# First 512 features' modulation multiplied as rows, with VectorE's half added by a product

## The chip, the core and the metric

One core of one Trainium2 chip runs the whole program. The metric is the device time of one execution in microseconds (us), the median of the runs shown. TensorE multiplies, ScalarE and VectorE do the elementwise work, GpSimd helps them, and SyncE issues most of the DMA transfers. Each engine takes its own instructions in order; semaphores tie them together.

## The reference, cut to what matters

The program is a transformer block: a mixer and a mixture of experts, both on 1024 tokens of 1024 features, in float32. Only its first step is touched: the condition `c` makes a shift and a scale per feature, and the normalised input is modulated with them.

```python
cond = jax.nn.silu(c)                                  # 1 x 1024
ada = (cond @ w_ada[l] + b_ada[l])[:, None, :]         # 1 x 6144
sh1, sc1, gt1, sh2, sc2, gt2 = jnp.split(ada, 6, axis=-1)
hn = rms_norm(h, g_pre_mix[l]) * (1.0 + sc1) + sh1     # 1024 x 1024
proj = hn @ w_in[l]
...
```

## The kernel before

**Pieces.** `w_ada` (1024 x 6144) is read in twelve pieces of 512 columns. Pieces 0 and 1 make the shift, pieces 2 and 3 the scale of the first and the last 512 features; the other eight are wanted later. A piece comes in two halves of 1 MB: half 0 holds the rows k = 0 to 3 (of 128 each), half 1 the rows k = 4 to 7. Pieces 0, 1 and from 4 on land in `adab`, 2 and 3 in `adab2` (the trace calls both `adab`).

**The first 512 features.** Pieces 2 and 0 are shared by two engines. TensorE multiplies half 0 in `straight`: the stationary operand is a 128x128 block of the piece, the moving one a single column of the condition (`small[:, 8 + k]`), so that the 512 results stand as four columns of PSUM bank 6. VectorE multiplies half 1 in `half_piece`: four steps add row blocks times the condition's entry into `acc0`, 128 partial sums for each feature. TensorE adds these up in `columns`, with a block of `acc0` as stationary operand and a column of `ones` as moving one. VectorE then adds the two results and `b_ada` and forms shift and scale (lines 1417 to 1423). Each product of f32 operands is two weight loads and two matmul records in the trace; a transpose is one.

**What stands around it.** SyncE loads x, then piece 2, half 0 of piece 0, chunk 0 of w_in (128 columns, two transfers), half 1 of piece 0, chunk 1, and pieces 3 and 1. ScalarE squares tokens, multiplies four tiles of `xt` by their norms, rounds chunks 0 and 1 of w_in into `wh` (`round_chunk`), and then waits for the modulation. VectorE runs `half_piece(2)`, four tiles of `xt`, `chunk_low(0)` (which makes `wl` from chunk 0 and its rounded form), `half_piece(0)`, `chunk_low(1)`, and the additions. TensorE turns three blocks of `xt` (`turn_xn`, twelve transposes) between `straight` and `columns`.

**After it.** For each of 16 blocks ScalarE writes scale times x plus shift from PSUM into `val4` and rounds it into `hnh`, VectorE writes the rest into `hnl`, and TensorE multiplies both by the first two chunks of w_in, then turns the next block. Between the blocks VectorE also works through pieces 3 and 1. Everything later, chunk after chunk of products and then the experts, follows on these.

**Semaphores.** `s_vecT` counts TensorE's steps, `s_acc` VectorE's finished sums, `s_cond` ScalarE's, `s_modc` says that shift and scale are there. SyncE's load of piece 4 waits for `s_vecT` before it writes over piece 0.

Of the kernel before, what the change touches and what calls it, by code (L numbers as in the profile page):

```python
# [18 lines left out]
F32 = mybir.dt.float32  # L19
# [3 lines left out]
ALU = mybir.AluOpType  # L23
ACT = mybir.ActivationFunctionType
AX = mybir.AxisListType

P = 128
# [4 lines left out]
HALF = 512  # L32
# [52 lines left out]
def build(nc, x, c, w_ada, b_ada, g_pre_mix, g_post_mix, w_in, lb_logits, hg_norm_g, pool_w, pool_scale,  # L85
          w_bhg, w_bpool, w_gate, b_gate, w_out, g_pre_ffn, g_post_ffn, w_rg, b_rg, w_re, b_re,
          w_eg, w_eu, w_ed, out):
    with ExitStack() as ctx:
        def at(name, shape, dt, kb):
            return nc.alloc_sbuf_tensor_at(name, shape, dt, offset=int(kb * KB))  # L90
# [8 lines left out]
        o = -(-nc.sbuf_base // KB)  # L99
        ident = at("ident", [P, P], F32, o + 0)  # L100
        ones = at("ones", [P, P], F32, o + 0.5)
        mask = at("mask", [P, 7, 64], I32, o + 1)
        cols = at("cols", [P, N_VEC], F32, o + 2.75)
        small = at("small", [P, 192], F32, o + 3)
        valr = at("valr", [P, 2, HALF], F32, o + 4)
        win2 = at("win2", [P, S], F32, o + 4)
        rowr = at("rowr", [1, HALF], F32, o + 8)
        hnh = at("hnh", [P, KC, S], F32R, o + 10)
        hnl = at("hnl", [P, KC, S], F32R, o + 42)
        raw = at("raw", [P, 2, KC, P], F32, o + 74)  # L110
# [5 lines left out]
        adab = at("adab", [P, 4, 4, HALF], F32, o + 130)  # L116
        adab2 = at("adab2", [P, 4, 4, HALF], F32, o + 42)
        acc0 = at("acc0", [P, 4, HALF], F32, o + 162)
# [104 lines left out]
        A = [ctx.enter_context(nc.psum_tensor(f"bank{k}", [P, HALF], F32)) for k in range(8)]  # L223
# [29 lines left out]
        Z = {n: sem(n) for n in names}  # L253
# [35 lines left out]
        def _(sp):  # L289
# [3 lines left out]
            def ada_half(piece, k):  # L293
                slot = 2 * (piece % 2)
                src = adav[:, 4 * k:4 * k + 4, bass.ts(piece, HALF)]
                if piece == 3:
                    sp.dma_start(adab2[:, slot + k], src).then_inc(s_ada[6], 16)
                elif piece == 2:
                    sp.dma_start(adab2[:, slot + k], src).then_inc(s_ada[4 + k], 16)
                else:  # L300
                    sp.dma_start(adab[:, slot + k], src).then_inc(s_ada[slot + k], 16)

            def ada(piece):
                for k in range(2):
                    if piece == 4:
                        sp.wait_ge(Z["s_vecT"], 2)
                    elif piece > 4:

                        sp.wait_ge(Z["s_acc"], 4 if piece == 5 else piece - 1)
                    ada_half(piece, k)  # L310
# [8 lines left out]
            def chunk_of(view, cn, slot, col, wait=True):  # L319
                chunk(cn, slot, view[:, 0:4, bass.ts(col, P)], view[:, 4:8, bass.ts(col, P)], wait)  # L320

            ada_half(2, 0)
            ada_half(2, 1)
            ada_half(0, 0)
            chunk_of(winv, 0, 0, W_IN_ORDER[0], False)
            ada_half(0, 1)
            chunk_of(winv, 1, 1, W_IN_ORDER[0] + 1, False)
            for piece in (3, 1):
                ada_half(piece, 0)
# [164 lines left out]
        def _(act):  # L494
# [38 lines left out]
            for t in range(4):  # L533
                do(xt[:, t], xt[:, t], ACT.Copy, scale=small[:, 48 + t:49 + t]).then_inc(Z["s_xs"], 1)

            def round_chunk(cn, slot, per_slot):

                act.wait_ge(Z[f"s_raw{slot}"], 32 * per_slot)
                if not (isinstance(cn, int) and cn < 2):
                    act.wait_ge(Z["s_mm"], cn - 1)  # L540
                do(wh[:, slot], raw[:, slot], ACT.Copy).then_inc(Z["s_hi"], 1)

            round_chunk(0, 0, 1)
            round_chunk(1, 1, 1)

            for n, (hf, k) in enumerate(BLOCKS):
                act.wait_ge(Z["s_modc"], 1 + k // 4)
                act.wait_ge(Z["s_xT"], n + 1)
                if n >= 4:
                    act.wait_ge(Z["s_hnv"], n - 3)  # L550
                do(val4[:, n % 4], A[XB[n % 3]][:, :], ACT.Identity, scale=small[:, 104 + k:105 + k],
                   bias=small[:, 72 + k:73 + k]).then_inc(Z["s_val"], 1)
                act.wait_ge(Z["s_val"], n + 1)
                do(hnh[:, k, bass.ts(hf, HALF)], val4[:, n % 4], ACT.Copy).then_inc(Z["s_hh"], 1)
                if n == 10:
                    act.wait_ge(Z["s_raw0"], 64)
                    do(wh2[:], raw[:, 0], ACT.Copy).then_inc(Z["s_hi"], 1)
# [322 lines left out]
        def _(pe):  # L880
            def mm(dst, l, r, start, stop, **kw):
                return nc.tensor.matmul(dst, l, r, start=start, stop=stop, **kw)  # L882
# [11 lines left out]
                    last = nc.tensor.transpose(A[XB[n % 3]][:, q * P:(q + 1) * P], xt[:, 4 * hf + q, k * P:(k + 1) * P], ident[:, :])  # L894
                last.then_inc(Z["s_xT"], 1)

            def straight(col, src):
                for j in range(4):
                    for k in range(4):
                        mm(A[6][:, col + j:col + j + 1], src[:, k, j * P:(j + 1) * P], small[:, 8 + k:9 + k], k == 0, k == 3)  # L900

            def columns(col, piece):
                for j in range(4):
                    last = mm(A[6][:, col + j:col + j + 1], acc0[:, piece, j * P:(j + 1) * P], ones[:, 0:1], True, True)
                return last

            pe.wait_ge(Z["s_cond"], 1)
            pe.wait_ge(s_ada[4], 16)
            straight(8, adab2[:, 0])
            pe.wait_ge(s_ada[0], 16)  # L910
            straight(0, adab[:, 0])
            pe.wait_ge(Z["s_cols"], 1)
            pe.wait_ge(Z["s_xs"], 4)
            for n in range(3):
                turn_xn(n)
            pe.wait_ge(Z["s_acc"], 1)
            pe.wait_ge(Z["s_const"], 2)
            columns(24, 2)
            pe.wait_ge(Z["s_acc"], 2)
            columns(16, 0).then_inc(Z["s_vecT"], 1)  # L920

            def modulation_late():

# [271 lines left out]
                    mm(A[7][:, 0:3 * P], onesb[:], iota3[:], True, True)  # L1195

            table(0, NA)
            pe.wait_ge(Z["s_vecT"], 4)
            keep_busy(14)
            turn_h(NT - 1)  # L1200
            keep_busy(4)
# [118 lines left out]
        def _(dve):  # L1320
# [94 lines left out]
            chunk_low(1, wh[:, 1], wl[:, 1])  # L1415

            sh, sc_ = small[:, 72:76], small[:, 104:108]
            dve.wait_ge(Z["s_vecT"], 2)
            own.link(V.tensor_tensor(sc_, A[6][:, 8:12], cols[:, C_BADA + 8:C_BADA + 12], ALU.add))
            own.link(V.tensor_tensor(sh, A[6][:, 0:4], cols[:, C_BADA:C_BADA + 4], ALU.add))  # L1420
            own.link(V.tensor_tensor(sc_, A[6][:, 24:28], sc_, ALU.add))
            own.link(V.tensor_tensor(sh, A[6][:, 16:20], sh, ALU.add))
            V.scalar_tensor_tensor(sc_, sc_, 1.0, cols[:, C_GPRE:C_GPRE + 4], ALU.add, ALU.mult).then_inc(Z["s_modc"], 1)

            def modulation_late():

                sh, sc_ = small[:, 76:80], small[:, 108:112]
                dve.wait_ge(Z["s_vecT"], 3)
                own.link(V.tensor_tensor(sc_, A[6][:, 12:16], cols[:, C_BADA + 12:C_BADA + 16], ALU.add))
                own.link(V.tensor_tensor(sh, A[6][:, 4:8], cols[:, C_BADA + 4:C_BADA + 8], ALU.add))  # L1430
                V.scalar_tensor_tensor(sc_, sc_, 1.0, cols[:, C_GPRE + 4:C_GPRE + 8], ALU.add, ALU.mult).then_inc(Z["s_modc"], 1)
# [239 lines left out]
            ramp = iotaC[:, 0:EG]  # L1671
            own.link(V.tensor_copy(small[:, 160:168], small[:, 148:156]))
            own.link(V.tensor_scalar(small[:, 160:168], small[:, 160:168], small[:, 148:149], None, ALU.subtract))
            dve.wait_ge(Z["s_vecT"], 4)
            own.link(V.tensor_tensor(brow[:], A[7][:, 0:G + E], brow[:], ALU.add))
            V.tensor_tensor(wr[:], wr[:], cols2[:, 0].unsqueeze(2).to_broadcast([P, KC, G + E]), ALU.mult).then_inc(Z["s_modc"], 1)

# [418 lines left out]
```

## Time and profile before

| | |
|---|---|
| median of 3 runs | 1426.2 us (1426.15 to 1426.63) |
| the profiled execution | 1425.32 us, its span 1423.6 us |
| TensorE busy | 1323.8 us, 93% of the span |
| VectorE busy | 988.0 us, 69% |
| ScalarE busy | 780.5 us, 55% |
| GpSimd busy | 237.8 us, 17% |
| moved by DMA | 346 MB, mean 243 GB/s |

A TensorE that is busy for 93% of the span says that little can be gained off it. It does not say what holds the first 36 us, in which not one of the large products runs. For that one reads the chain of waits in order of time, then the durations of single instructions in that stretch.

In the rows below PE is TensorE's matmul, PEld its weight load, DVE VectorE, ACT ScalarE, SP SyncE (SPq its queue of transfers). L882 is the line of the helper through which all matmuls go, so its rows are told apart by what they read: `bank<-small,adab` is `straight`, `bank<-ones,acc` is `columns`, `bank<-ident,xt` is `turn_xn`, `bank<-hnh,wh` one of the large products, and `bank<-acc,ones` a sum that the later pieces 4 to 11 use, with one stationary column and 512 moving ones.

### The profile page before, as it was taken

What the parts mean: (1) busy time and instruction counts of PE and PEld (TensorE: products, weight loads), DVE (VectorE), ACT (ScalarE), POOL (GpSimd) and SP (SyncE); (2) the same over time, 40 slices, a digit from 0 to 9 for tenths busy, and PEclk for the clock granted to TensorE, in tenths of its full rate; (3) what the DMA queues carried; (4) which work ended last, traced back from release to release, by engine and by line L of the source; (5) the groups of instructions that cost most, each with busy time, mean ns of one, the idle gap of its engine ahead of it and who ended that gap; (6) DMA issues with size and microseconds to landing.
All of it is one profiled execution on the core that took longest, in us unless ns stands there. A gap on an engine that the chain in (4) does not pass through costs nothing.

```text
span 1423.6 us, 19448 instructions
## 1 busy us (share of the span) xinstructions
PE 1323.8 (93%) x6491; PEld 1101.4 (77%) x6491; DVE 988.0 (69%) x1266; ACT 780.5 (55%) x924; POOL 237.8 (17%) x157
## 2 busy tenths in 40 slices
PE   5899999989999998999999799999999999999950
PEld 5777786878888887787887588888888888888840
DVE  5687780035655665446658798888888888888957
ACT  4621134244444443534323487778888887777833
POOL 0022222111111110343000111111111111112014
PEclk9999999999999999999999899999999999999985
DMA  9446322222222223554354799999999999999959
GB/s 376 172 148 222 119 52 70 93 70 74 71 66 66 66 66 125 186 212 152 119 192 175 249 354 409 410 410 410 410 410 410 410 410 410 410 410 410 410 190 293
DMA packets 196036, 346.03 MB, mean 243 GB/s; under 512 B 12359, under 2 KB 62599, under 8 KB 195997
## 3 DMA queue, kind: packets, MB, share of 16 engines
q1 hardware_dynamic: 179840, 287.25, 54.5%
q0 software_dynamic: 7776, 28.32, 5.7%
q10 hardware_dynamic: 8380, 29.97, 5.2%
q8 instruction: 22, 0.36, 0.1%
q14 instruction: 18, 0.14, 0.0%
HBM read 303.54 MB, written 41.96 MB: 243 GB/s over the span
## 4 chain that ended last, share of the span: by engine, by line
PE 88%; DVE 6%; ACT 3%; DMA 1%; issue 1%; POOL 0%; SPq 0%; ACTq 0%; DVEq 0%
PE bank L882 83%; PE bank L1215 2%; PE bank L1240 1%; DVE el L1857 1%; DMA adab<-in_w_ada_dram 1%; ACT gt L498 1%; DVE yo L1949 1%; DVE acc L1358 1%; DMA Y<-y_d,dest 0%; PE bank L1127 0%; DVE ov L1542 0%; PE bank L894 0%; DVE yo L1932 0%; DVE hnl L1437 0%; POOL Y L2056 0%
## 5 line engine op out<-in xcount | busy, mean ns | idle before, releaser
L1857 DVE TENSOR_TENSOR el<-raw,eh 128x2048 fp32r<-128x2048 f32 x192 | 432.3, 2285 | 50.9 <-ACT eh L498 50.6
L498 ACT ACTIVATE eh<-raw 128x2048 fp32r<-128x2048 f32 x192 | 361.6, 1913 | 52.0 <-DMA raw<-in_w_exp_up_dram 40.6
L882 PE MATMUL bank<-hnh,wh 128*128 128x512 f32 x576 | 231.6, 402 | 5.0 <-DVE hnl L1437 4.5
L882 PE MATMUL bank<-hnh,wl 128*128 128x512 f32 x576 | 228.9, 397 | 0.0
L882 PE MATMUL bank<-hnl,wh 128*128 128x512 f32 x576 | 228.0, 396 | 0.0
L882 PE MATMUL bank<-eh,xTh 128*128 128x512 f32 x512 | 206.5, 403 | 1.4 <-DVE xTl L1861 1.4
L882 PE MATMUL bank<-el,xTh 128*128 128x512 f32 x512 | 200.4, 391 | 0.0
L1984 POOL TENSOR_TENSOR wl<-raw,wh 128x1024 fp32r<-128x1024 f32 x41 | 102.8, 2508 | 481.8 <-ACT wh L498 481.8
L882 PE MATMUL bank<-eh,xTl 128*128 128x512 f32 x512 | 159.1, 392 | 0.0
L882 PEld LDWEIGHTS bank<-hnh,wh 128*128 128x128 f32 x576 | 109.1, 189 | 33.9 <-issue 10.5
L882 PEld LDWEIGHTS bank<-hnh,wl 128*128 128x128 f32 x576 | 109.0, 189 | 21.4
L882 PEld LDWEIGHTS bank<-hnl,wh 128*128 128x128 f32 x576 | 109.1, 189 | 20.8 <-issue 0.2
L882 PEld LDWEIGHTS bank<-eh,xTl 128*128 128x128 f32 x512 | 96.7, 189 | 20.9
L882 PEld LDWEIGHTS bank<-eh,xTh 128*128 128x128 f32 x512 | 96.9, 189 | 20.4 <-DVE xTl L1861 1.8
L882 PEld LDWEIGHTS bank<-el,xTh 128*128 128x128 f32 x512 | 96.9, 189 | 18.2
L2033 POOL COPY idxc<-idxt 128x1 int32 x30 | 39.9, 1331 | 407.6 <-PE bank L1215 407.6
L882 PE MATMUL bank<-eh,aTh 128*128 128x512 f32 x256 | 99.7, 389 | 1.7 <-DVE aTl L1870 1.7
L882 PE MATMUL bank<-eh,aTl 128*128 128x512 f32 x256 | 99.8, 390 | 0.0
L882 PE MATMUL bank<-el,aTh 128*128 128x512 f32 x256 | 99.6, 389 | 0.0
L498 ACT ACTIVATE Ee<-Dd 128x512 f32<-128x512 f32 x64 | 39.4, 629 | 53.5 <-DVE Dd L1560 27.1
L1579 DVE COPY_PREDICATED Sc<-mask,bank 128x256 f32<-128x256 int32 x56 | 29.4, 526 | 51.7 <-PE bank L882 51.0
L1358 DVE SCALAR_TENSOR_TENSOR acc<-adab,small,acc 128x512 f32<-128x512 f32 x60 | 61.4, 1023 | 1.9
(285 smaller groups left out, 2065.5 us busy)
## 6 DMA issues: line engine op xcount, KB each, us to landing
raw<-in_w_exp_gate_dram SPq DMA_DIRECT2D x64, 1024.0 KB, 12.6
raw<-in_w_exp_up_dram SPq DMA_DIRECT2D x64, 1024.0 KB, 13.1
raw<-in_w_exp_down_dram SPq DMA_DIRECT2D x64, 1024.0 KB, 11.9
adab<-in_w_ada_dram SPq DMA_DIRECT2D x24, 1024.0 KB, 7.3
y_d<-yy ACTq DMA_DIRECT2D x32, 512.0 KB, 6.0
raw<-in_w_in_dram SPq DMA_DIRECT2D x40, 256.0 KB, 6.0
spill<-gt ACTq DMA_DIRECT2D x20, 512.0 KB, 2.6
raw<-in_w_gate_dram SPq DMA_DIRECT2D x32, 256.0 KB, 4.9
```

The costliest lines, as they stand in the source:

```text
L498: return nc.scalar.activation(out_, in_, f, **kw)
L882: return nc.tensor.matmul(dst, l, r, start=start, stop=stop, **kw)
L1215: last = nc.tensor.transpose(A[4][:, k * P:k * P + BLK], xg[0:BLK, b].rearrange("p (n k) -> p k n", k=KC)[:, 4 * q + k], ident[0:BLK, 0:BLK])
L1240: last = nc.tensor.transpose(A[5][:, k * P:k * P + BLK], aa[0:BLK, b].rearrange("p (n k) -> p k n", k=FF // P)[:, k], ident[0:BLK, 0:BLK])
L1358: own.link(V.scalar_tensor_tensor(dst, row, sc_, dst, ALU.mult, ALU.add))
L1579: V.copy_predicated(dst, mask[:, k - 1].rearrange("p (n b) -> p n b", b=h).unsqueeze(1).to_broadcast([P, H, 64 // h, h]), A[4 + k % 2][:, ...
L1857: V.tensor_tensor(el[:, slot], raw6[slot], eh[:, HOME[slot]].bitcast(F32), ALU.subtract).then_inc(Z["s_plo"], 1)
L1949: return V.scalar_tensor_tensor(yo[:, t], yo[:, t], yrs[:, t:t + 1], rows[:, 3], ALU.mult, ALU.mult)
L1984: PL.tensor_tensor(wl[:, b], raw[:, b], wh[:, b].bitcast(F32), ALU.subtract).then_inc(Z["s_lo"], 1)
L2033: PL.tensor_copy(idxc[0:BLK, b], idxt[0:BLK, col]).then_inc(Z["s_idx"], 1)
```

## The change

TensorE's part of pieces 2 and 0 is now multiplied the other way round. `mod_sum` has a column of the condition as stationary operand and streams the 512 columns of the piece past it, so that the result is a row in bank 0 or 1. `mod_rest` adds VectorE's half to that row, with a column of `ones` as stationary operand and `acc0` as moving one. ScalarE copies the finished row to `rowm` (`mod_row`), and `mod_columns` turns it into four columns of bank 6 with four products whose contraction is over a single partition. VectorE has two additions fewer. SyncE issues half 1 of piece 0 ahead of chunk 0. The counts of `s_vecT` move accordingly.

```diff
@@ sync
-                        sp.wait_ge(Z["s_vecT"], 2)
+                        sp.wait_ge(Z["s_vecT"], 3)
...
             ada_half(0, 0)
+            ada_half(0, 1)
             chunk_of(winv, 0, 0, W_IN_ORDER[0], False)
-            ada_half(0, 1)
             chunk_of(winv, 1, 1, W_IN_ORDER[0] + 1, False)
@@ scalar
+            def mod_row(n):
+
+                act.wait_ge(Z["s_vecT"], 2 + n)
+                do(rowm[0:1, n], A[n][0:1, :], ACT.Copy).then_inc(Z["s_cond"], 1)
+
+            mod_row(0)
+
...
             round_chunk(0, 0, 1)
             round_chunk(1, 1, 1)
 
+            mod_row(1)
@@ tensor
-            def straight(col, src):
+            def mod_sum(n, src):
+
+                for k in range(4):
+                    mm(A[n][0:1, :], small[:, 8 + k:9 + k], src[:, k, :], k == 0, False)
+
+            def mod_rest(n, piece):
+                mm(A[n][0:1, :], ones[:, 0:1], acc0[:, piece], False, True).then_inc(Z["s_vecT"], 1)
+
+            def mod_columns(n, col):
+
+                pe.wait_ge(Z["s_cond"], 3 + n)
                 for j in range(4):
-                    for k in range(4):
-                        mm(A[6][:, col + j:col + j + 1], src[:, k, j * P:(j + 1) * P], small[:, 8 + k:9 + k], k == 0, k == 3)
+                    last = mm(A[6][:, col + j:col + j + 1], rowm[0:1, n, j * P:(j + 1) * P], ones[0:1, 0:1], True, True)
+                return last
...
-            straight(8, adab2[:, 0])
+            mod_sum(0, adab2[:, 0])
+            pe.wait_ge(Z["s_acc"], 1)
+            pe.wait_ge(Z["s_const"], 2)
+            mod_rest(0, 2)
             pe.wait_ge(s_ada[0], 16)
-            straight(0, adab[:, 0])
+            mod_sum(1, adab[:, 0])
+            mod_columns(0, 8)
             pe.wait_ge(Z["s_cols"], 1)
             pe.wait_ge(Z["s_xs"], 4)
             for n in range(3):
                 turn_xn(n)
-            pe.wait_ge(Z["s_acc"], 1)
-            pe.wait_ge(Z["s_const"], 2)
-            columns(24, 2)
             pe.wait_ge(Z["s_acc"], 2)
-            columns(16, 0).then_inc(Z["s_vecT"], 1)
+            mod_rest(1, 0)
+            mod_columns(1, 0).then_inc(Z["s_vecT"], 1)
@@ vector
-            dve.wait_ge(Z["s_vecT"], 2)
+            dve.wait_ge(Z["s_vecT"], 4)
             own.link(V.tensor_tensor(sc_, A[6][:, 8:12], cols[:, C_BADA + 8:C_BADA + 12], ALU.add))
             own.link(V.tensor_tensor(sh, A[6][:, 0:4], cols[:, C_BADA:C_BADA + 4], ALU.add))
-            own.link(V.tensor_tensor(sc_, A[6][:, 24:28], sc_, ALU.add))
-            own.link(V.tensor_tensor(sh, A[6][:, 16:20], sh, ALU.add))
```

On TensorE, from the start of the modulation to the first large products, there stood before (`adab_66` is `adab2`, `acc_67` is `acc0`; in brackets the semaphores waited for):

```order
L882 MATMUL bank<-small,adab_66 128x1 [waits s_ada4,s_cond,s_const]
L882 MATMUL bank<-small,adab_66 128x1 x15
L882 MATMUL bank<-small,adab 128x1 [waits s_ada0]
L882 MATMUL bank<-small,adab 128x1 x15
L894 MATMUL bank<-ident,xt 128x128 [waits s_xs,s_cols]
L894 MATMUL bank<-ident,xt 128x128 x11
L882 MATMUL bank<-ones,acc_67 128x1 [waits s_const,s_acc]
L882 MATMUL bank<-ones,acc_67 128x1 x3
L882 MATMUL bank<-ones,acc_67 128x1 [waits s_acc]
L882 MATMUL bank<-ones,acc_67 128x1 x3
```

In the same place there stands now (`adab_67` is `adab2`, `acc_68` is `acc0`):

```order
L891 MATMUL bank<-adab_67,small 1x512 [waits s_ada4,s_cond,s_const]
L891 MATMUL bank<-adab_67,small 1x512 x3
L891 MATMUL bank<-acc_68,ones 1x512 [waits s_const,s_acc]
L891 MATMUL bank<-adab,small 1x512 [waits s_ada0]
L891 MATMUL bank<-adab,small 1x512 x3
L891 MATMUL bank<-ones,rowm 128x1 [waits s_cond]
L891 MATMUL bank<-ones,rowm 128x1 x3
L903 MATMUL bank<-ident,xt 128x128 [waits s_xs,s_cols]
L903 MATMUL bank<-ident,xt 128x128 x11
L891 MATMUL bank<-acc_68,ones 1x512 [waits s_acc]
L891 MATMUL bank<-ones,rowm 128x1 [waits s_cond]
L891 MATMUL bank<-ones,rowm 128x1 x3
```

The first sum of VectorE's is now waited for ahead of the second piece's products, the transposes stand behind the first row's columns, and behind them only the second row's last product and its columns are left.

On SyncE, from piece 2 to pieces 3, there stood before:

```order
L299 DMA adab_66<-in_w_ada_dram 128x4x512 x2
L301 DMA adab<-in_w_ada_dram 128x4x512
L316 DMA raw<-in_w_in_dram 128x4x128
L317 DMA raw<-in_w_in_dram 128x4x128
L301 DMA adab<-in_w_ada_dram 128x4x512
L316 DMA raw<-in_w_in_dram 128x4x128
L317 DMA raw<-in_w_in_dram 128x4x128
L297 DMA adab_66<-in_w_ada_dram 128x4x512 x2
```

In the same place there stands now:

```order
L300 DMA adab_67<-in_w_ada_dram 128x4x512 x2
L302 DMA adab<-in_w_ada_dram 128x4x512 x2
L317 DMA raw<-in_w_in_dram 128x4x128
L318 DMA raw<-in_w_in_dram 128x4x128
L317 DMA raw<-in_w_in_dram 128x4x128
L318 DMA raw<-in_w_in_dram 128x4x128
L298 DMA adab_67<-in_w_ada_dram 128x4x512 x2
```

Both halves of piece 0 come first, and both chunks of w_in behind them.

On ScalarE, from the scaling of `xt` to the first block, there stood before:

```order
L498 ACTIVATE xt<-xt,small 128x1024 [waits s_scaled]
L498 ACTIVATE xt<-xt,small 128x1024 x3
L498 ACTIVATE wh<-raw 128x1024 [waits s_raw0]
L498 ACTIVATE wh<-raw 128x1024 [waits s_raw1]
L498 ACTIVATE val_69<-bank,small 128x512 [waits s_xT,s_modc]
```

In the same place there stands now:

```order
L499 ACTIVATE xt<-xt,small 128x1024 [waits s_scaled]
L499 ACTIVATE xt<-xt,small 128x1024 x3
L499 ACTIVATE rowm<-bank 1x512 [waits s_vecT]
L499 ACTIVATE wh<-raw 128x1024 [waits s_raw0]
L499 ACTIVATE wh<-raw 128x1024 [waits s_raw1]
L499 ACTIVATE rowm<-bank 1x512 [waits s_vecT]
L499 ACTIVATE val_70<-bank,small 128x512 [waits s_xT,s_modc]
```

The first row's copy stands ahead of both rounded chunks, the second's behind them.

## Rows read from the trace of the kernel before

**Rows 1.** The page: the chain that ended last, by line.
```profile
PE bank L882 83%; PE bank L1215 2%; PE bank L1240 1%; DVE el L1857 1%; DMA adab<-in_w_ada_dram 1%; ACT gt L498 1%; DVE yo L1949 1%; DVE acc L1358 1%; DMA Y<-y_d,dest 0%; PE bank L1127 0%; DVE ov L1542 0%; PE bank L894 0%; DVE yo L1932 0%; DVE hnl L1437 0%; POOL Y L2056 0%
```

**Rows 2.** The chain in order of time, 4 to 37 us: start, us, what.
```profile
4.65 12.13 DMA adab<-in_w_ada_dram
...
16.92 13.78 PE bank L882 x64
30.71 2.66 PE bank L894 x12
33.37 1.76 PE bank L882 x16
...
35.15 0.17 DVE small L1419
...
36.13 0.79 ACT val L498
```

**Rows 3.** The timeline of TensorE at 52 and 83 us: start, us, instruction, idle before.
```profile
52.33 0.50 PE L882 MATMUL bank<-hnh,wh 128*128 128x512 f32 x1 [0.27 <-DVE hnl L1437]
...
83.28 1.02 PE L882 MATMUL bank<-acc,ones 128*1 128x512 f32 x2
```

**Rows 4.** Stretches: PE, PEld, DVE, ACT, POOL busy us, granted clock, DMA share, GB/s.
```profile
16.80:30.50 13.70, 13.58 (x64) 13.61 (x65) 11.48 (x22) 7.85 (x8) 0.00 (x0) 1.00 1.07 394
...
35.20:38.40 3.20, 0.00 (x0) 0.00 (x0) 1.55 (x7) 2.21 (x4) 0.00 (x0) 0.75 1.10 380
38.40:43.20 4.80, 4.76 (x13) 3.89 (x14) 4.62 (x8) 2.67 (x5) 0.00 (x0) 0.50 1.05 400
43.20:50.00 6.80, 6.80 (x39) 5.59 (x37) 6.60 (x10) 4.77 (x7) 0.00 (x0) 0.97 0.24 73
```

**Rows 5.** Instructions by tile: ns min/median/max, first and last start.
```profile
L882 PEld LDWEIGHTS bank<-small,adab x64: 288/333/333, 16.9 to 30.3; 128*128 128x128 f32 x64
...
L882 PEld LDWEIGHTS bank<-ones,acc x16: 192/192/337, 32.9 to 34.8; 128*128 128x128 f32 x16
...
L894 PEld LDWEIGHTS bank<-ident,xt x12: 224/230/370, 30.4 to 32.7; 128*128 128x128 f32 x12
...
L894 PEld LDWEIGHTS bank<-ident,xt x20: 139/141/144, 43.9 to 51.7; 128*128 128x128 f32 x20
...
L882 PE MATMUL bank<-acc,ones x16: 591/592/592, 83.3 to 168.1; 128*1 128x512 f32 x16
...
L1471 DVE TENSOR_TENSOR rowr<-bank,valr x8: 678/679/680, 84.3 to 168.7; 1x512 f32<-1x512 f32 x8
```

**Rows 6.** The timeline of VectorE and ScalarE, 19 to 38 us: start, us, instruction.
```profile
20.67 2.33 DVE L1374 SCALAR_TENSOR_TENSOR acc<-adab,small,acc 128x512 f32<-128x512 f32 x3
...
26.70 0.48 DVE L1372 TENSOR_SCALAR acc<-adab,small 128x512 f32<-128x512 f32 x1
27.22 2.33 DVE L1374 SCALAR_TENSOR_TENSOR acc<-adab,small,acc 128x512 f32<-128x512 f32 x3
...
20.15 4.27 ACT L498 ACTIVATE xt<-xt,small 128x1024 f32<-128x1024 f32 x4 [1.38 <-DVE small L1389]
24.33 1.04 ACT L498 ACTIVATE wh<-raw 128x1024 fp32r<-128x1024 f32 x1
```

**Rows 7.** SyncE's issues (start, us), and their median us to landing, in the same order.
```profile
6.65 4.58 SPq L301 DMA_DIRECT2D adab<-in_w_ada_dram  x1
...
13.69 2.44 SPq L317 DMA_DIRECT2D raw<-in_w_in_dram  x1
16.17 2.45 SPq L301 DMA_DIRECT2D adab<-in_w_ada_dram  x1
...
adab<-in_w_ada_dram SPq DMA_DIRECT2D x1, 1024.0 KB, 15.3
...
raw<-in_w_in_dram SPq DMA_DIRECT2D x1, 256.0 KB, 9.7
...
adab<-in_w_ada_dram SPq DMA_DIRECT2D x1, 1024.0 KB, 9.8
```

More of the change, by code:

```diff
@@ L107, in build @@
         rowr = at("rowr", [1, HALF], F32, o + 8)
+        rowm = at("rowm", [1, 2, HALF], F32, o + 176)
         hnh = at("hnh", [P, KC, S], F32R, o + 10)
@@ L1197, in _ @@
             table(0, NA)
-            pe.wait_ge(Z["s_vecT"], 4)
+            pe.wait_ge(Z["s_vecT"], 6)
             keep_busy(14)
@@ L1427, in modulation_late @@
                 sh, sc_ = small[:, 76:80], small[:, 108:112]
-                dve.wait_ge(Z["s_vecT"], 3)
+                dve.wait_ge(Z["s_vecT"], 5)
                 own.link(V.tensor_tensor(sc_, A[6][:, 12:16], cols[:, C_BADA + 12:C_BADA + 16], ALU.add))
@@ L1673, in _ @@
             own.link(V.tensor_scalar(small[:, 160:168], small[:, 160:168], small[:, 148:149], None, ALU.subtract))
-            dve.wait_ge(Z["s_vecT"], 4)
+            dve.wait_ge(Z["s_vecT"], 6)
             own.link(V.tensor_tensor(brow[:], A[7][:, 0:G + E], brow[:], ALU.add))
```

## The prediction

> **What bounds the kernel now.** I read the page first: TensorE's products of line 882 are 83% of the chain that ended last [rows 1], so almost all of the span is TensorE streaming. The change touches only what lies ahead of that stream, so I went to the chain in order of time [rows 2]. It starts with the first megabyte of w_ada, which lands at 16.78. Then TensorE has it without a break: 64 records of `straight` to 30.70, twelve transposes to 33.37, 16 records of `columns` to 35.13. Five small additions on VectorE follow (35.15 to 36.11) and at 36.13 ScalarE starts on the first block of `val4`. That start is the number to forecast, since all later work follows it.
>
> From there VectorE sets the pace: the chain goes through it until TensorE takes over at 52.33, having waited only 0.27 us for it there [rows 3], and it is busy for 4.62 of 4.80 us and 6.60 of 6.80 us from 38.4 to 50 [rows 4]. So an earlier start at 36.13 moves the rest one for one, and a TensorE that is faster in the first blocks brings nothing.
>
> **Which level TensorE's clock has.** The clock column reads 1.00 (2.4 GHz) from 16.8 to 30.5 [rows 4]. The durations say otherwise: loading 128 columns of f32 takes 333 ns in `straight` and 192 ns in `columns` for the same shape, and the transposes' loads take 230 ns ahead of `columns` and 141 ns later [rows 5]. So `straight` and the transposes ran at the low level (1.2 GHz) and `columns` at the high one; I go by the durations, and read the column only where the level has changed since. Then the engine did nothing from 35.2 to 38.4, the mean fell to 0.75, and the first wide products ran at 0.50 until 43.2 [rows 4]. What stood before the rises was a stretch of transposes, or of wide products; 13.58 busy us of loads with one moving column did not raise it [rows 4, 5].
>
> The Trainium skill ("TensorE: Matmul & The Clock Gate", Part 1) says that the default is the low level and that being busy releases it; by this `straight` would have been released, which its 333 ns deny. Taken at its word it would make the first rival below impossible.
>
> **The change part by part.**
>
> *TensorE's products.* `straight` was 16 products per piece, each two records, 64 in 13.78 us for two pieces: 0.215 us a record, and one must think of them as weight loads. `mod_sum` is 4 products per piece, 8 records, each streaming 512 columns past a stationary column. That form stands in the trace, from `acc1`: two records in 1.02 us from the first start to the last end [rows 3], at the high level. One alone lasts 0.592, so the step is 1.02 - 0.592 = 0.43 us, and at the low level twice that, 0.86. A piece is 8 x 0.43 = 3.4 us or 8 x 0.86 = 6.9 us; the old form at the low level was 6.9. So the products get cheaper only by way of the clock. I take it that the wide stream raises it, as wide products did by 43.2, and that it is up a few us after 16.92. Then `mod_sum(0)` ends about 22.8, `mod_rest(0)` waits for VectorE's sum until 23.0 (20.67 + 2.33 [rows 6]) and ends at 24.1; `mod_sum(1)` to 27.5; `mod_columns(0)` by `columns`' rate (16 records in 1.76) 0.9 us to 28.4; twelve transposes at 0.11 us (half of 2.66/12) to 29.7. By itself TensorE would be 3.7 us ahead of the 33.37 of before.
>
> *SyncE's order.* The second half of piece 0 now goes ahead of chunk 0 of w_in. The queues are full there (DMA share 1.07 [rows 4]), so bytes land in order. Before: the first half of piece 0 lands at 6.65 + 15.3 = 21.95, chunk 0 at 13.69 + 9.7 = 23.39, the second half at 16.17 + 9.8 = 25.97 [rows 7]. Exchanged, the second half lands at 21.95 + 2.58 = 24.53 and chunk 0 at 25.97. The second half did not hold anyone: VectorE got to it at 26.70, after chunk 0's low part. Chunk 0 does now: ScalarE rounds it at 24.33 [rows 6] and would from 25.97, 1.64 us later. VectorE's program still has `chunk_low(0)` ahead of `half_piece(0)`, so the end of `half_piece(0)`, 27.22 + 2.33 = 29.55 before, goes to 31.2. The wait of pieces 4's load for `s_vecT` comes true sooner than before and lies in front of nothing urgent: zero.
>
> *ScalarE.* Two copies of a 1x512 row out of PSUM. No such row exists on ScalarE; VectorE's on one partition takes 0.678 us [rows 5], ScalarE's block of 128x512 out of PSUM 0.79 [rows 2]. Bounds 0.6 and 0.8, I take 0.75. `mod_row(0)` stands between the four copies of `xt` (end 24.42 [rows 6]) and `round_chunk(0)`; it ends at 25.2, before chunk 0 lands: hidden. If its cover were gone it would cost its 0.75.
>
> *The new path to the end.* `mod_rest(1)` can't start before 31.3, with TensorE idle since 29.7. It takes 1.02, to 32.4; `mod_row(1)` to 33.2; `mod_columns(1)`, 8 records of 128 stationary columns and one partition. The trace has none with one partition: bounds 0.4 us (half of `columns`' rate) and 1.7 us (`straight`'s rate); I take `columns`' 0.88 and 0.1 for the last, to 34.3. VectorE then has three additions in place of five, 0.6 for 0.98, to 34.9. That is 1.2 us earlier than 36.13. If the clock falls in the idle time before `mod_rest(1)`, as it did between 35.2 and 38.4, the product and the columns cost 0.86 + 0.88 more, and the start is 36.6, 0.5 us later than before. The idle stretches here (1.6 us and 0.9 us) are shorter than that one, so I lean to the high level: 0.6 us earlier.
>
> So TensorE's gain of some 3.7 us is mostly lost to a chain of chunk 0, its low part, VectorE's half and a row that goes PSUM, ScalarE, TensorE again. The profiled execution took 1425.3 us; less 0.6 it is 1424.7. The median of the runs shown, 1426.2, lies 0.9 above it, so the forecast is **1425.6**. From the two ends of this paragraph (1.2 earlier, 0.5 later), with chunk 0 landing 0.5 us earlier or later and 0.2 for the row copies, the likeliest case's own range is 1.9 earlier to 1.2 later, 1424.3 to 1427.4. A measurement of this kernel can tell about 0.2%, 2.85 us, from no change: this is within.
>
> **The rivals.**
>
> *The clock stays low (slower).* One stationary column may be too little to raise it; nothing in the trace shows a stretch made only of such products. For it: busy time alone did not raise it in `straight`. Against: transposes with 128 moving columns did. Then `mod_sum(0)` ends at 23.8, `mod_rest(0)` at 25.5, `mod_sum(1)` at 32.4, `mod_columns(0)` (8 x 0.215) at 34.1, twelve transposes at 36.8. If these raise the clock as before, `mod_rest(1)` ends at 37.8, the row at 38.5, the columns at 39.6, VectorE at 40.2: 4.1 us later, 1430.3. If they don't, 1.7 more: 1432.0. It decides when TensorE passes the transposes later than 31.2, which is when the level is still low at about 26.
>
> The Trainium skill (the same page, Part 4) says that transposes don't bring the clock up. By that this rival is at its upper end; the trace speaks against it, as `columns` right behind twelve transposes load in 192 ns.
>
> *VectorE's half isn't late (faster).* If chunk 0 still lands by 24.4, `half_piece(0)` ends at 29.55 as before, TensorE goes from the transposes (29.7) straight on: `mod_rest(1)` to 30.7, the row to 31.5, columns to 32.6, VectorE to 33.2. 2.9 us earlier, 1423.3. Against it is the order in which everything in [rows 7] landed.
>
> *The gain doesn't come although the path is shorter.* TensorE starts the blocks sooner and at the low level for longer; with only 0.27 us to spare, each us of low level more than before costs 0.5 us. A level that rises 2 us later takes 0.7 back: within the forecast's range, no change.
>
> **How the numbers follow.** The forecast 0.71, the last rival 0.06 (both within 0.2%), the low clock 0.17, the punctual half 0.06. So faster 0.06, same 0.77, slower 0.17. From 1424.3 to 1427.4 lie some 0.75; to hold 8 in 10 the range goes up into the low-clock case, to 1430.8, where its likelier variant ends.
>
> **What would show each step.** Right: loads and products of `mod_sum(1)` in steps of 0.43 us; ScalarE waiting for chunk 0 until about 26 and `half_piece(0)` ending about 31.2; TensorE idle between the transposes and `mod_rest(1)`; ScalarE's first `val4` at 34.9 to 36.6. Wrong: steps of 0.86 to the end of `mod_sum(1)`, transposes after 34, first `val4` near 40; or `half_piece(0)` done by 29.6 and first `val4` near 33.

## The result, and the profile after

| | before | after |
|---|---|---|
| median of 20 runs each | 1426.41 us (1424.84 to 1429.08) | 1424.54 us (1421.89 to 1426.28) |
| profiled execution's span | 1423.6 us | 1422.7 us |
| ratio of the runs | | 0.9984, 95% interval 0.9978 to 0.9990 |

The change makes the kernel faster by 0.16%, some 2.3 us, with an interval of 1.4 to 3.1 us. The forecast was 0.6 us, 1425.6. The time lies in the range, but the likeliest case was a change too small to tell from none, and the measured gain is clear of none and three to four times as large as forecast.

The timeline of the changed kernel over the stretch in question (start, us, instruction, what ended the idle time before it; `bank<-adab,small` with 128x512 is `mod_sum`, `bank<-acc,ones` `mod_rest`, `bank<-ones,rowm` `mod_columns`):

```profile
16.11 5.59 PE L891 MATMUL bank<-adab,small 128*1 128x512 f32 x8 [7.79 <-DMA adab<-in_w_ada_dram]
...
22.76 1.02 PE L891 MATMUL bank<-acc,ones 128*1 128x512 f32 x2 [1.06 <-DVE acc L1395]
...
23.61 3.60 PE L891 MATMUL bank<-adab,small 128*1 128x512 f32 x8
...
25.21 1.06 ACT L499 ACTIVATE wh<-raw 128x1024 fp32r<-128x1024 f32 x1 [0.61 <-DMA raw<-in_w_in_dram]
...
27.14 1.05 PE L891 MATMUL bank<-ones,rowm 1*128 1x1 f32 x8
...
27.96 2.33 DVE L1395 SCALAR_TENSOR_TENSOR acc<-adab,small,acc 128x512 f32<-128x512 f32 x3
28.12 1.53 PE L903 MATMUL bank<-ident,xt 128*128 128x128 f32 x12
...
30.34 1.02 PE L891 MATMUL bank<-acc,ones 128*1 128x512 f32 x2 [0.69 <-DVE acc L1395]
...
31.39 0.59 ACT L499 ACTIVATE rowm<-bank 1x512 f32<-1x512 f32 x1 [3.60 <-PE bank L891]
...
32.03 1.05 PE L891 MATMUL bank<-ones,rowm 1*128 1x1 f32 x8 [0.68 <-ACT rowm L499]
...
33.71 0.78 ACT L499 ACTIVATE val<-bank,small 128x512 f32<-128x512 f32 x1 [1.73 <-DVE small L1442]
```

Where [rows 2] had TensorE without a break from 16.92 to 35.13, it now waits in front of each `mod_rest` for VectorE. The second wait, 0.69 us, ends with `half_piece(0)` (27.96 + 2.33 = 30.29), which stood behind chunk 0 of w_in: ScalarE waited 0.61 us for that chunk's transfer. So the chain of the forecast is there, link by link. The first piece took 5.59 us, the second 3.60: the level rose during the first, by the stream of wide products, as forecast.

ScalarE's first `val4` starts at 33.71, where [rows 2] had 36.13: 2.4 us earlier. The granted clock of the same kernel (columns as in [rows 4]):

```profile
30.50:33.30 2.80, 1.90 (x10) 0.96 (x8) 1.08 (x2) 0.59 (x1) 0.00 (x0) 1.00 1.05 408
33.30:35.20 1.90, 0.00 (x0) 0.00 (x0) 0.34 (x3) 1.46 (x3) 0.00 (x0) 0.63 1.06 411
35.20:38.40 3.20, 2.38 (x6) 1.95 (x7) 3.13 (x5) 2.54 (x4) 0.00 (x0) 0.50 1.10 378
```

The level stayed up through both short waits and fell only behind the last column. The first wide products ran at the low level again (0.50), as before the change.

The first product of block 8 stands for the end of this stretch: before (first line) and after (second line) it waits for VectorE, and it starts 22.8 us behind the first `val4` in both.

```profile
58.95 0.50 PE L882 MATMUL bank<-hnh,wh 128*128 128x512 f32 x1 [0.92 <-DVE hnl L1437]
```

```profile
56.52 0.50 PE L891 MATMUL bank<-hnh,wh 128*128 128x512 f32 x1 [0.92 <-DVE hnl L1456]
```

So 2.4 us are still there at block 8, but the two spans differ by 0.9 us only. From there to the end of the span the execution after took 1366.2 us and the one before 1364.7, in code that the change doesn't touch; over all profiles below that rest is 1363.2 to 1366.2 us. One pair of spans can't show a gain of 2 us.

### The profile page after: what moved, and what is told of

It is laid out like the page before. It is cut to its first block, busy times and chain, and to the rows that moved or that the text cites. A ratio compares the mean times of both kernels' runs of the same rounds, so it can differ in the third digit from the quotient of the medians.

```text
span 1422.7 us, 19360 instructions
## 1 busy us (share of the span) xinstructions
PE 1321.3 (93%) x6447; PEld 1087.5 (76%) x6447; DVE 985.0 (69%) x1264; ACT 781.9 (55%) x926; POOL 250.2 (18%) x157
## 4 chain that ended last, share of the span: by engine, by line
PE 86%; DVE 6%; ACT 3%; DMA 2%; issue 1%; SPq 1%; POOL 0%; ACTq 0%; DVEq 0%
PE bank L891 82%; PE bank L1236 2%; PE bank L1261 1%; DVE el L1876 1%; ACT gt L499 1%; DVE yo L1968 1%; DMA raw<-in_w_in_dram 1%; DVE acc L1379 1%; SPq L302 0%; ACT L499 0%; DMA Y<-y_d,dest 0%; PE bank L1148 0%; DVE ov L1561 0%; ACT ysq L499 0%; DVE yo L1951 0%
```

## Experiments

Each ratio is against the kernel before, timed beside the variant on the same chip; its median there was 1426.4 to 1426.9 us. Ratios of variants on different chips are compared by their intervals alone. One kernel's runs scatter by 2 to 3 us to either side, so that the place of the first `val4` in the profile says more than one time; from there to the first product of block 8 it took 22.8 to 23.2 us in every profile but the one named below, where it took 23.6.

| run | first val4, us | median, us | ratio and 95% interval |
|---|---|---|---|
| before | 36.13 | 1426.41 | |
| before, second profile | 37.34 | 1427.20 (one run) | |
| after | 33.71 | 1424.54 | 0.9984 (0.9978 to 0.9990) |
| after, once more | 34.63 | 1424.11 | 0.9983 (0.9974 to 0.9992) |
| old order of the loads | 33.27 | 1422.89 | 0.9975 (0.9965 to 0.9984) |
| VectorE's half first | 33.13 | 1422.09 | 0.9967 (0.9954 to 0.9979) |
| one piece more | 36.68 | 1425.67 | 0.9992 (0.9983 to 1.0001) |
| before, clock raised | 35.31 | 1426.05 | 0.9995 (0.9986 to 1.0004) |
| before, clock to be held | 44.13 | 1434.31 | 1.0049 (1.0035 to 1.0063) |
| before, new order of the loads | 36.66 | 1426.15 | 0.9997 (0.9988 to 1.0006) |
| after, idle time filled | 35.00 | 1423.87 | 0.9974 (0.9963 to 0.9985) |
| half first, product ahead of transposes | 31.79 | 1420.55 | 0.9961 (0.9948 to 0.9975) |

**Theory**, as it stood after the result: the new path is chunk 0's landing, its rounding, `chunk_low(0)`, `half_piece(0)`, `mod_rest(1)`, the row's way, and what the rows bring TensorE is the clock alone. **Rivals**: the new order of the loads is part of the gain; the row form is cheaper by itself; the low level in the first blocks costs time.

### The order of the loads taken back

```diff
             ada_half(0, 0)
-            ada_half(0, 1)
             chunk_of(winv, 0, 0, W_IN_ORDER[0], False)
+            ada_half(0, 1)
```

> The changed kernel with SyncE's order as it was before (chunk 0 of w_in ahead of half 1 of piece 0). My theory, revised by the trace of the changed kernel: what sets its path is chunk 0's landing (ScalarE waited 0.61 us for it and rounds from 25.21), its low part, and VectorE's half_piece(0), which ends at 30.29, 0.69 us after TensorE is through its transposes. With chunk 0 back in front, half_piece(0) starts after the rounding as in the kernel before (26.4 to 26.7) and ends at 29.3 to 29.6, TensorE goes on at 29.7, ScalarE's first val4 comes at 33.1 in place of 33.71, and the time is 0.6 us less than the changed kernel's. Rival: the new order of the loads is part of the gain; then half 1 lands later, VectorE waits for it, and val4 comes later than 33.71 by up to 0.8 us.

```profile
27.52 2.33 DVE L1395 SCALAR_TENSOR_TENSOR acc<-adab,small,acc 128x512 f32<-128x512 f32 x3
28.44 1.53 PE L903 MATMUL bank<-ident,xt 128*128 128x128 f32 x12
...
29.90 1.02 PE L891 MATMUL bank<-acc,ones 128*1 128x512 f32 x2
```

(The timeline of this variant.) `half_piece(0)` ends at 29.85 and `mod_rest(1)` follows the transposes without a wait. `val4` came at 33.27, expected 33.1. So by the path the exchange of the loads was not part of the gain and took some of it back. The times point the same way (1422.9 us), but the interval overlaps that of the changed kernel, so that they alone don't rank the two.

### VectorE's half ahead of chunk 0's low part

```diff
-            chunk_low(0, wh[:, 0], wl[:, 0])
             half_piece(0, adab[:, 1], (s_ada[1], 16))
+            chunk_low(0, wh[:, 0], wl[:, 0])
```

> The changed kernel with VectorE's half_piece(0) ahead of chunk_low(0). My theory: half 1 of piece 0 has landed by 25, half_piece(0) runs 25.4 to 28.2, no longer last; TensorE goes straight from its transposes (29.65) to mod_rest(1), val4 at 33.1 in place of 33.71, 0.6 us less. The two low parts then end at 30.7 and hold nobody. Rival: half 1 lands late (after 26.5) and half_piece(0) still ends at 29.5 or later: gain 0.6 or less, with VectorE waiting for a DMA. If VectorE's half isn't what is waited for, the time stays.

```profile
25.97 2.33 DVE L1395 SCALAR_TENSOR_TENSOR acc<-adab,small,acc 128x512 f32<-128x512 f32 x3
...
29.76 1.02 PE L891 MATMUL bank<-acc,ones 128*1 128x512 f32 x2
```

(The timeline.) The half ends at 28.30, and the transposes are now last. `val4` at 33.13, expected 33.1; the time 1422.1. With the run before this shows the path twice, from two sides: chunk 0 held VectorE's half, and VectorE's half held TensorE.

### One piece more on TensorE

```diff
+            for k in range(4):
+                mm(A[2][0:1, :], small[:, 8 + k:9 + k], adab[:, 0, k, :], k == 0, k == 3)
             mod_sum(1, adab[:, 0])
```

> The changed kernel with four more products of the form of mod_sum, on the same data, into a bank that nobody reads, ahead of mod_sum(1). It measures the price of such a piece and the slack of TensorE. Theory: eight records of 0.43 us, 3.4 us; TensorE stood idle for 0.69 us ahead of mod_rest(1), so val4 comes 2.7 us later than 33.71, at 36.4, about where it was before the change, and the gain is gone (1426.5 to 1427). If a piece goes at the low level, 6.9 us: val4 at 39.9. If TensorE isn't near the path, less than 1 us.

```profile
23.91 7.03 PE L891 MATMUL bank<-adab,small 128*1 128x512 f32 x16
...
33.31 1.02 PE L891 MATMUL bank<-acc,ones 128*1 128x512 f32 x2
...
36.68 0.78 ACT L499 ACTIVATE val<-bank,small 128x512 f32<-128x512 f32 x1 [1.73 <-DVE small L1444]
```

(The timeline.) 7.03 us in place of 3.60: a piece costs 3.43 us at the high level. `val4` came at 36.68, expected 36.4, and the time was no longer told from the kernel before. In this profile `half_piece(0)` ended at 31.23, so with TensorE's usual work `mod_rest(1)` would have had to wait until then: its slack was larger than the 0.69 us that the first profile shows. Against the second profile, with a wait of 1.38 us, the sum comes out: 3.43 - 1.38 is 2.05 us, and 34.63 + 2.05 is 36.68. The median, expected at 1426.5 to 1427, is 1425.7; its interval leaves room for a small gain.

### The kernel before, with the clock raised ahead of it

```diff
             pe.wait_ge(Z["s_const"], 2)
+            for _ in range(16):
+                mm(A[3][0:1, 0:P], ones[:, 0:1], ones[:, :], True, True)
```

> The kernel before, with 16 products of 128 columns of ones against one stationary column of ones put into TensorE's idle time ahead of the modulation (into a bank that nobody reads). It has the old form of the products and the old order. Theory A, the gain comes from the clock: the stream raises it before 16.8, straight's records go at 0.107 us in place of 0.215, the first piece ends at 20.2, the second (half 0 lands at 21.9) at 25.4, transposes at 26.8, and VectorE's half_piece(0) (29.55) becomes last: columns to 30.6, five additions, val4 at 31.5, 4.6 us earlier than 36.13. Theory B, loads with one moving column do not hold the level: straight falls back and val4 stays within 1 us of 36.1. Theory C, the gain is in the form and not in the clock: straight stays at 0.215 us a record and val4 at 36.1.

```profile
16.45 3.91 PE L882 MATMUL bank<-small,adab 128*128 128x1 f32 x32 [1.95 <-DMA adab<-in_w_ada_dram]
...
21.44 6.99 PE L882 MATMUL bank<-small,adab 128*128 128x1 f32 x32 [1.08 <-DMA adab<-in_w_ada_dram]
...
30.88 3.41 PE L882 MATMUL bank<-ones,acc 128*128 128x1 f32 x16
```

(The timeline; `bank<-small,adab` is `straight`.) The same 32 records of the old form take 3.91 us for the first piece, the last half microsecond of it at the low level, and 6.99 for the second. At the high level the old form costs about what a row costs (3.43 to 3.60 us): the row is not cheaper by itself, as the forecast had it. But the level fell near the end of the first piece, with TensorE busy all the time since its start:

```profile
16.45:20.30 3.85, 3.85 (x32) 3.82 (x32) 1.84 (x9) 1.85 (x3) 0.00 (x0) 0.93 1.05 410
20.40:21.40 1.00, 0.00 (x0) 0.00 (x0) 0.93 (x3) 1.00 (x2) 0.00 (x0) 0.50 1.12 347
```

(The granted clock of this variant.) The outcome is that of theory B: `val4` at 35.31, and the rest of the path at the low level. That the loads with one moving column let the level fall is not shown by itself, since TensorE had also waited 1.95 us just ahead of them. What they don't do is shown without that: the second piece's loads, 6.99 us without a break, left the level low, as did those of [rows 5]. In each profile of the changed kernel the level rose during the first row's stream and stayed up to the second row's columns at least.

### The same, with a stream between the groups

```diff
                         mm(A[6][:, col + j:col + j + 1], src[:, k, j * P:(j + 1) * P], small[:, 8 + k:9 + k], k == 0, k == 3)
+                    for _ in range(2):
+                        mm(A[3][0:1, 0:P], ones[:, 0:1], ones[:, :], True, True)
```

> The kernel before with the 16 products of ones ahead of the modulation, and two more of them after each group of four products of straight: the old form, old order, with streaming columns among the loads. In the run with the 16 alone the first piece's records went at 0.11 us, then the level fell and the second piece's went at 0.215 again. Theory: what the rows bring is the clock that a stream of columns holds. Then both pieces go at the high level (0.86 + 0.43 us for each group, 5.2 us a piece: 17.0 to 22.2 and to 27.4), transposes to 28.9, columns behind half_piece(0) (29.5) to 30.5, val4 at 31.6, 4.5 us earlier than 36.13 and earlier than the changed kernel, which has the rows' way through ScalarE and back; time 1421.9. Rival: the form itself is worth something beyond the clock, so the old form stays behind the changed kernel's 33.7; or the level falls in spite of the stream, val4 at 38 to 40.

```profile
16.18 1.02 PE L882 MATMUL bank<-small,adab 128*128 128x1 f32 x8 [1.44 <-DMA adab<-in_w_ada_dram]
17.13 0.84 PE L882 MATMUL bank<-ones 128*1 128x128 f32 x4
17.90 1.87 PE L882 MATMUL bank<-small,adab 128*128 128x1 f32 x8
```

(The timeline.) The theory missed: the level fell behind the first group, during the first added products (0.84 us for four records that take 1.01 at the low level), and did not come back, so that the additions only made the path longer. The rival's fall of the level came, but with `val4` at 44.13 where it had 38 to 40. Here too TensorE had waited just ahead, 1.44 us; what the later groups show is that this little streaming among the loads did not bring the level back. What the old form would give with the level held throughout was not measured.

### The exchange of the loads alone

The kernel before with nothing but the new order of `ada_half(0, 1)` and chunk 0.

> The kernel before with only SyncE's exchange: half 1 of piece 0 ahead of chunk 0 of w_in. Theory: chunk 0 is then rounded near 26.1 and half_piece(0) ends near 31.2 in place of 29.55, as in the changed kernel, but here TensorE is through the transposes only at 33.4, so columns, the additions and val4 (36.1) stay where they were: no change in the time, within the scatter of 0.1%. Rival: the exchange is worth something by itself: val4 moves by more than 0.3 us.

```profile
27.84 2.33 DVE L1374 SCALAR_TENSOR_TENSOR acc<-adab,small,acc 128x512 f32<-128x512 f32 x3
29.64 2.80 PE L894 MATMUL bank<-ident,xt 128*128 128x128 f32 x12
...
32.23 3.41 PE L882 MATMUL bank<-ones,acc 128*128 128x1 f32 x16
```

(The timeline.) VectorE's half ends at 30.17, later than in [rows 6], and nobody notices: the time stays. TensorE had begun 0.9 us earlier than in [rows 2], yet `val4` came 0.5 us later, because `columns` took 3.41 us where [rows 2] has 1.76. A second profile of the kernel before tells which of the two is the usual one.

### The kernel before, profiled again

> The kernel before once more, for a second profile: how far its starts move from one execution to another. Expected: half_piece(0) ends at 29.5, TensorE through columns at 35.1, val4 at 36.1, each within 0.5 us; and ahead of line 990's transposes near 234 us either a fall of the granted clock as in the first profile, or none and 1.1 us less from there on.

```profile
16.67 13.79 PE L882 MATMUL bank<-small,adab 128*128 128x1 f32 x64 [6.98 <-DMA adab<-in_w_ada_dram]
30.32 2.80 PE L894 MATMUL bank<-ident,xt 128*128 128x128 f32 x12
32.91 3.41 PE L882 MATMUL bank<-ones,acc 128*128 128x1 f32 x16
```

(The timeline.) The expectation of 36.1 within 0.5 us missed: here too `columns` ran at the low level, and `val4` came at 37.34, 1.2 us later than in the profile of the forecast. Of three profiles of the old form without added products, only the first had the rise ahead of `columns`. The granted clock of this execution shows nothing of it:

```profile
33.30:36.30 3.00, 3.00 (x15) 2.94 (x14) 0.00 (x0) 0.00 (x0) 0.00 (x0) 1.00 1.05 407
```

The column reads 1.00 while 128 columns load in 333 ns. In these profiles it is to be believed only behind the first change that it shows.

### The changed kernel, profiled again

> The changed kernel once more, for a second profile and more times. In its first profile chunk 0 of w_in was rounded from 25.21, in two variants with the same order of loads from 26.09 and 26.15, and TensorE began at 16.11 where the others began at 17.0. If that first execution had its loads early, this one shows chunk 0 rounded near 26.0, half_piece(0) ending near 31.1 and val4 at 34.5, which is the prediction's path with the clock kept at the high level (34.9). Otherwise val4 stays near 33.7 and the prediction's landing of chunk 0 (25.97) was too late by 0.8 us. The time: 1424.2 to 1425.2.

```profile
26.13 1.06 ACT L499 ACTIVATE wh<-raw 128x1024 fp32r<-128x1024 f32 x1 [1.31 <-DMA raw<-in_w_in_dram]
...
28.88 2.33 DVE L1395 SCALAR_TENSOR_TENSOR acc<-adab,small,acc 128x512 f32<-128x512 f32 x3
...
34.63 0.78 ACT L499 ACTIVATE val<-bank,small 128x512 f32<-128x512 f32 x1 [1.73 <-DVE small L1442]
```

(The timeline.) Chunk 0 is rounded from 26.13, `half_piece(0)` ends at 31.21. `val4` came at 34.63, expected 34.5. The first profile's loads were early.

### The idle time ahead of the first block filled

```diff
             mod_columns(1, 0).then_inc(Z["s_vecT"], 1)
+            for _ in range(12):
+                mm(A[3][0:1, 0:P], ones[:, 0:1], ones[:, :], True, True)
```

> The changed kernel with 12 products of ones against one column of ones behind mod_columns(1), in TensorE's idle time ahead of the first block (2.6 us at the high level), into a bank that nobody reads. Theory: they hold the clock, so that the first wide products do not run at 0.50, but VectorE sets the pace of these blocks (22.8 us from the first val4 to the first product of block 8 in all runs so far): at most 0.3 us from val4 on, time as the changed kernel's. Rival: the low level in the first blocks costs time; then the stretch from val4 to block 8 shortens by 1 us or more and the time falls by as much.

```profile
32.79 1.58 PE L891 MATMUL bank<-ones,rowm 1*128 1x1 f32 x8 [0.68 <-ACT rowm L499]
...
34.30 5.28 PE L891 MATMUL bank<-ones 128*1 128x128 f32 x24
...
35.00 0.78 ACT L499 ACTIVATE val<-bank,small 128x512 f32<-128x512 f32 x1 [2.26 <-DVE small L1444]
```

(The timeline.) The test missed its aim: the level had fallen within `mod_columns(1)` already, 1.58 us in place of 1.05, and the filling ran at the low level, to 39.58. So the first block began 2.2 us late on TensorE (at 39.51, where 35.00 + 2.31, as in the other profiles, is 37.31). From `val4` to block 8 it took 23.55 us in place of 22.8: of 2.2 us only 0.7 reached the path. That isn't VectorE's pace alone, as the blocks themselves then ran at the high level. The time is the changed kernel's within the scatter.

The rival is answered by two other profiles. Between `val4` and block 8 the granted clock was low for 6.8 us in the first profile of the changed kernel and for 3.4 us with the old order of the loads and in the version below, yet the stretch took 22.81, 22.82 and 22.85 us. So 3.4 us less of the low level gained nothing there; with more of it, 8.4 us in the kernel before with the clock raised, it took 23.15.

### A version that beats both

The changed kernel with VectorE's half first, as above, and on TensorE:

```diff
-            for n in range(3):
-                turn_xn(n)
             pe.wait_ge(Z["s_acc"], 2)
             mod_rest(1, 0)
+            turn_xn(0)
             mod_columns(1, 0).then_inc(Z["s_vecT"], 1)
+            turn_xn(1)
+            turn_xn(2)
```

> The changed kernel with VectorE's half_piece(0) ahead of chunk_low(0), and on TensorE mod_rest(1) ahead of the transposes: one block is turned while ScalarE copies the second row, two behind the second row's columns. Theory: with VectorE's half early (28.2) TensorE was last, and the transposes (1.5 us) stood in the path. mod_rest(1) at 28.4, the row's copy to 30.0, columns to 31.1, val4 at 31.7 in place of 33.13; time 1420.7, 1.4 us less than with the half alone moved. If ScalarE then waits for the second and third block (xT), part of it comes back: val4 at 31.7 but the second block 0.5 us late; VectorE's pace behind it covers that. If the time doesn't follow val4, something behind the first blocks sets it.

```profile
28.42 1.02 PE L891 MATMUL bank<-acc,ones 128*1 128x512 f32 x2
29.36 0.66 PE L903 MATMUL bank<-ident,xt 128*128 128x128 f32 x4
...
30.11 1.05 PE L891 MATMUL bank<-ones,rowm 1*128 1x1 f32 x8
31.09 1.09 PE L903 MATMUL bank<-ident,xt 128*128 128x128 f32 x8
```

(The timeline.) The first block's transposes fit into the time in which ScalarE copies the row. `val4` at 31.79, expected 31.7; 1420.55 us, 0.9961 (0.9948 to 0.9975): 0.39% under the kernel before, more than twice what the change as it was made brings (its interval ends at 0.9975, the changed kernel's begin at 0.9978 and 0.9974).

## Why the prediction was right or wrong, point by point

- **The bound and its place: right.** First `val4` as the number that matters, and the way from there to block 8 unchanged: 22.8 us in both, and with 3.4 us less of the low level 22.8 us again. From 31.79 to 44.13 the medians follow it, from 1420.55 to 1434.31 us.
- **The products: right.** Steps of 0.43 us (3.43 us for a piece), the old form about equal to it at the high level (3.91 against 3.60 us), and the level raised within the first piece, during the wide stream. The rival with the clock staying low did not happen. The rule of the Trainium skill ("TensorE: Matmul & The Clock Gate", Part 1) that being busy releases the clock does not agree with the second piece of the variant with the clock raised: TensorE was busy for 6.99 us with loads and the level stayed low.
- **The transposes as what raised the level in [rows 5]: once in three.** In the other two profiles of the old form without added products, `columns` behind the same twelve transposes took 3.41 us, at the low level.
- **The landing of chunk 0 and VectorE's half: right, within the scatter of the loads.** Forecast 25.97 and 31.2; the second profile rounds chunk 0 from 26.13 and ends the half at 31.21, the first had its loads early (25.21 and 30.29). Of the seven profiles with the new order, four round it from 25.97 to 26.15 and three from 25.07 to 25.21. Both undone orders confirm the link.
- **The row's way: right in sum, in part by luck.** The copy and its wait took 0.68 us for 0.75, the columns of one partition 1.05 for 0.98. From `mod_rest(1)` to `val4` it took 3.37 us in both profiles; the forecast's terms (1.02, 0.75, 0.88, 0.1 and 0.6) make 3.35. But the forecast went from 31.3 to 34.9, which is 3.6: it rounded up at each step, and so lost 0.25 us.
- **The last step of the sum, the term for the clock: wrong.** The path was worked out at the high level (1.2 us earlier) and with 0.86 + 0.88 us for a level that falls ahead of `mod_rest(1)` (0.5 later), and 0.6 was taken as a lean between them. The level stayed up through waits of 0.69 and 0.68 us (first profile) and of 1.38 and 0.68 us (second): the term was nothing there. Without it and with the terms added up, the forecast's path is 1.5 us earlier, and the second profile gives 36.13 - 34.63 = 1.5 us, the first 2.4. The worry was not empty: in the filled variant, whose code is the same up to there, the level fell within the last columns, behind waits of 0.91 and 0.68 us, and cost 0.53 us.
- **The number it was counted from: wrong, and not seen.** The 36.13 of [rows 2] came from an execution in which the clock rose just ahead of `columns`. In the second profile it had not, and `val4` stood at 37.34. From there the gain is 2.7 us to the second profile of the change and 3.6 to the first. So the four pairs of profiles say 1.5, 2.4, 2.7 and 3.6 us; the measured gain of 2.3 us with its interval of 1.4 to 3.1 lies among them. How often the one or the other happens in the timed runs can't be told from a few profiles, so the split of the 2.3 us between these two steps stays open. The prediction had a hint of it: its profiled execution took 0.9 us less than the median.
- **The rival with VectorE's half on time** had the right price for its own condition (2.9 us at 33.2): with chunk 0 in its old place, `val4` came at 33.27, and with the half made early at 33.13.

## What to carry to other kernels

Where an engine's stretch may run at either of two clock levels, work the sum out for both, look at more than one profile of the stretch that is to be replaced, and don't settle on a mean between two cases that both have a mechanism. A product with a long stream cost no more here than its twin with long weight loads at the same level (3.4 to 3.6 against 3.9 us a piece), and the level rose during the stream and not during the loads. When a bound engine is relieved, look at once at who is last next: here a chunk that nobody needed yet stood in front of the half that everybody waited for.

## What the runs showed of the hardware that was not expected

- Busy time alone did not bring TensorE's high level here: 6.99 us of loads with one moving column, back to back, ran at the low level to their end, and so did loads with four records of 128 streaming columns behind every eight. With the level raised beforehand it fell near the end of 32 such loads that stood behind a wait of 1.95 us; which of the two let it fall was not separated.
- The clock column of the profile reads 1.00 until its first change, even at the low level (333 ns per load at 1.00 in the second profile of the kernel before).
- The scatter of the runs has a visible part in the clock. Behind the first eight transposes of `vT`, near 235 us, TensorE waits 1.8 us in every execution; in some the level falls soon after it and in some it doesn't. The granted clock of the kernel before (first line) and of the second profile of the changed kernel (second line) in the same stretch:

```profile
238.00:240.00 2.00, 1.80 (x9) 1.57 (x8) 0.00 (x0) 1.27 (x3) 0.79 (x1) 0.54 0.00 1
```

```profile
238.00:240.00 2.00, 1.20 (x9) 0.92 (x9) 0.00 (x0) 1.59 (x4) 0.00 (x0) 1.00 0.64 176
```

From the first transpose of `vT` to the first product with `poolw` it took 8.58 us in the one (234.02 to 242.60) and 7.44 in the other (232.51 to 239.95). The second profile of the kernel before took 7.4 us too, with the same code as the first: 1.1 us that no change of the code explains.
